# Attention over pairs of key blocks: 64-row rotary matmuls, two row-sum accumulators, scores one pair ahead

### What does this kernel compute?

```python
BATCH, SEQ, N_HEADS, NOPE_DIM, ROPE_DIM, V_DIM, KV_LORA = 2, 8192, 4, 128, 64, 128, 128
q = (rms_norm(c_q, g_cq) @ w_uq).reshape(B, S, N_HEADS, 192)        # 128 plain + 64 rotary
kv = (rms_norm(c_kv, g_ckv) @ w_ukv).reshape(B, S, N_HEADS, 256)
k_nope, v = kv[..., :128], kv[..., 128:]
k = concatenate([k_nope, broadcast(k_pe)], -1)                      # one rotary key for all heads
q, k = rms_norm(q, g_q), rms_norm(k, g_k)
...                                                                 # rotation of the last 64
s = einsum('bqhd,bkhd->bhqk', q, k) / sqrt(192)
s = where(k_pos <= q_pos, s, -1e30)
o = einsum('bhqk,bkhd->bqhd', softmax(s), v)
```

### What was edited?

Key blocks are taken two at a time. The rotary keys of an even block lie on the upper 64 partitions of `KrT`, those of the odd block after it on the lower 64; `QrT` holds one copy on both halves, without zeros. Each rotary score is a matmul over 64 rows, on the upper or the lower half of the array, into a bank of its own. In a pair, the two plain scores are issued first, then the masks, then the two rotary ones. The scores of the next pair are issued before the exponentials of the current one. Even and odd blocks are added into separate accumulators, four `racc` tiles instead of two, and `finish_head` sums eight row-sum matmuls instead of four.

```diff
-    QrT = A("QrT", [128, 2, 4, 512], BF16)
+    QrT = A("QrT", [128, 4, 512], BF16)
...
-    S.op("pool", lambda e: e.memset(QrT[:], 0.0), (), [QrT])
...
-        cp("act", KrT[hp:hp + 64, col0:col0 + 512].rearrange("p (a b) -> p a b", a=4), ptk[hp:hp + 64, 0:4, :],
-           [bk[7]], [KrT])
+        for hf in range(2):
+            cp("act", KrT[hf * 64:hf * 64 + 64, G * 256:(G + 1) * 256].rearrange("p (a b) -> p a b", a=2),
+               ptk[hf * 64:hf * 64 + 64, hf:4:2, :], [bk[7]], [KrT])
...
-            cp("act", QrT[0:64, 0, :, s * 128:(s + 1) * 128], ptn[0:64, 4:8, :], [bk[4 + par]], [QrT])
-            cp("act", QrT[64:128, 1, :, s * 128:(s + 1) * 128], ptn[64:128, 4:8, :], [bk[4 + par]], [QrT])
+            cp("act", QrT[:, :, s * 128:(s + 1) * 128], ptn[:, 4:8, :], [bk[4 + par]], [QrT])
...
-        racc = [A("racc0", [128, 512], F32), A("racc1", [128, 512], F32)]
+        racc = [A("racc%d" % i, [128, 512], F32) for i in range(4)]
...
-                mm(bk[6].h[:, s_ * 4 + hh:s_ * 4 + hh + 1], racc[hh % 2][:, s_ * 128:(s_ + 1) * 128], ones_f[:],
-                   True, True, [racc[hh % 2], ones_f], [bk[6]], sig=(s_ == 3))
+                for i_ in range(2):
+                    rc_ = racc[2 * (hh % 2) + i_]
+                    mm(bk[6].h[:, s_ * 4 + hh:s_ * 4 + hh + 1], rc_[:, s_ * 128:(s_ + 1) * 128], ones_f[:],
+                       i_ == 0, i_ == 1, [rc_, ones_f], [bk[6]], sig=(s_ == 3 and i_ == 1))
...
+            def s_pair(p, ip):
+                c0 = c0_of(2 * p)
+                r = 2 * p - 16 * m
+                pss = [bk[(2 * ip) % 4], bk[(2 * ip + 1) % 4]]
+                for i in range(2):
+                    kb = 2 * p + i
+                    mm(pss[i].h[:, c0:512], KcT[:, kb * 128:(kb + 1) * 128], QpT[:, h, c0:512], True, False, [QpT],
+                       [pss[i]], sig=False)
+                if r >= 0:
+                    for i in range(2):
+                        midx = ((r // 4) % 2) * 4 + ((r + i) % 4)
+                        mm(pss[i].h[:, c0:c0 + 128], idb[:], maskb[:, midx, :], False, False, [idb, maskb], [pss[i]],
+                           sig=False)
+                for i in range(2):
+                    mm(pss[i].h[:, c0:512], KrT[64 * i:64 * i + 64, p * 128:(p + 1) * 128],
+                       QrT[64 * i:64 * i + 64, h, c0:512], False, True, [QrT], [pss[i]])
+
+            s_pair(0, it // 2)
+            for p in range(nk // 2):
+                if p + 1 < nk // 2:
+                    s_pair(p + 1, it // 2 + 1)
+                for i in range(2):
+                    kb = 2 * p + i
+                    c0 = c0_of(kb)
+                    ps = bk[it % 4]
+                    ptb = pt[it % NPT]
+                    act(ptb[:, c0:512], ps.h[:, c0:512], AF.Exp, [ps, zerob], [ptb], scale=rstdk[:, kb, h:h + 1],
+                        bias=zerob[:])
+                    if kb < 2:
+                        cp("dve", racc[2 * (h % 2) + i][:], ptb[:], [ptb], [racc[2 * (h % 2) + i]])
+                    else:
+                        rc = racc[2 * (h % 2) + i]
+                        tt("dve", rc[:, c0:512], rc[:, c0:512], ptb[:, c0:512], ALU.add, [rc, ptb], [rc])
+                    mm(po.h[:, c0:512], Vp[:, kb, :], ptb[:, c0:512], kb == 0, kb == nk - 1, [ptb], [po],
+                       sig=(kb == nk - 1))
+                    it += 1
+                    if h > 0 and kb == 5:
+                        finish_head(h - 1)
+                    if m == 0 and kb % 3 == 2:
+                        wepi_consume()
```

More of the change, by code:

```diff
@@ L669, in kv_back_b @@
         yield
-        hp = 0 if G < 8 else 64
-        col0 = (G % 8) * 512
-        cp("act", KrT[hp:hp + 64, col0:col0 + 512].rearrange("p (a b) -> p a b", a=4), ptk[hp:hp + 64, 0:4, :],
-           [bk[7]], [KrT])
+        for hf in range(2):
+            cp("act", KrT[hf * 64:hf * 64 + 64, G * 256:(G + 1) * 256].rearrange("p (a b) -> p a b", a=2),
+               ptk[hf * 64:hf * 64 + 64, hf:4:2, :], [bk[7]], [KrT])
         job_consume()
@@ L973, in build_program @@
             po = bk[4 + h % 2]
[L974 to L990, removed]
             def c0_of(kb):
```

### Where does the old version spend its time?

One profiled execution on the slowest core, in us unless ns is written; L12 is line 12 of the kernel. 1 busy time (PEld: TensorE's weight loads), 2 busy tenths in 40 slices (PEclk: granted clock), 3 DMA queues, 4 the chain that ended last, 5 costly groups with the idle time before them and its releaser, 6 DMA issues.

```text
span 1698.3 us, 22578 instructions; the slowest of 8 cores (1692.3 to 1698.3 us)
## 1 busy us (share of the span) xinstructions
PE 1101.1 (65%) x5973; PEld 572.1 (34%) x6060; DVE 952.5 (56%) x1560; ACT 964.3 (57%) x1668; POOL 89.8 (5%) x144
## 2 busy tenths in 40 slices
PE   0254556454786743898674478887764488988775
PEld 0243445322443321444332242333332243333332
DVE  5476777546662326477332557777223657777632
ACT  0465577542583434388444437887444258988644
POOL 1023233300000000000000000000000000000000
PEclk9967677665887866899796789998886589999888
DMA  2556554010241110000012000000111000000011
GB/s 68 159 188 222 185 180 141 17 48 0 77 147 57 43 62 1 1 1 1 32 57 74 1 1 1 1 1 25 35 41 62 1 1 1 1 1 1 32 41 40
DMA packets 27148, 87.05 MB, mean 51 GB/s; under 512 B 4464, under 2 KB 7792, under 8 KB 27024
## 3 DMA queue, kind: packets, MB, share of 16 engines
q1 hardware_dynamic: 27024, 85.61, 15.1%
HBM read 77.21 MB, written 8.39 MB: 50 GB/s over the span
## 4 chain that ended last, share of the span: by engine, by line
DVE 31%; PE 27%; ACT 19%; issue 14%; DMA 6%; DVEq 1%; ACTq 1%; SPq 1%; POOL 0%; POOLq 0%
PE bk L382 24%; DVE racc L352 15%; ACT pt L349 5%; DMA xt<-x_kv 3%; PE bk L389 3%; ACT gt L349 2%; DMA xo<-x_own 2%; ACT e L349 2%; DVEq L157 1%; DVE ssqkn L379 1%; ACT sjk L349 1%; ACT x1b L349 1%; DVE sq L352 1%; ACT sj L349 1%; ACT sqj L349 1%
## 5 line engine op out<-in xcount | busy, mean ns | idle before, releaser
L349 ACT ACTIVATE pt<-bk,zerob,rstdk 128x512 bf16<-128x512 f32 (+3 forms) x640 | 432.5, 716 | 67.5 <-PE bk L382 22.9
L352 DVE TENSOR_TENSOR racc<-racc,pt 128x512 f32<-128x512 f32 (+3 forms) x624 | 380.6, 610 | 114.2 <-DVE racc L352 59.0
L382 PE MATMUL bk<-pt,Vp 128*128 128x512 bf16 (+3 forms) x629 | 221.5, 352 | 56.6 <-ACT pt L349 46.3
L382 PE MATMUL bk<-QrT,KrT 128*128 128x512 bf16 (+3 forms) x634 | 230.4, 363 | 1.7 <-issue 0.8
L382 PE MATMUL bk<-QpT,KcT 128*128 128x512 bf16 (+3 forms) x621 | 224.5, 362 | 4.9 <-ACT rbc L349 3.7
L382 PEld LDWEIGHTS bk<-pt,Vp 128*128 128x128 bf16 x640 | 62.4, 97 | 232.4 <-issue 224.6
L382 PE MATMUL bk<-xTh,w_own 128*128 128x260 bf16 (+1 forms) x768 | 122.1, 324 | 5.8 <-ACT ccs L367 4.2
L382 PEld LDWEIGHTS bk<-xTh,w_own 128*128 128x128 bf16 x768 | 78.6, 103 | 48.9 <-issue 9.0
L382 PE MATMUL bk<-w_o,idb 128*128 128x512 bf16 x244 | 87.7, 519 | 2.0 <-issue 1.8
L349 ACT ACTIVATE sqj<-xt 128x1024 bf16<-128x1024 f32 x64 | 67.3, 1052 | 34.4 <-DMA xt<-x_kv 30.9
L382 PEld LDWEIGHTS bk<-QrT,KrT 128*128 128x128 bf16 x640 | 63.7, 100 | 65.6 <-issue 9.8
(11 more groups left out here) (189 smaller groups left out, 1662.5 us busy)
## 6 DMA issues: line engine op xcount, KB each, us to landing
xt<-x_kv SPq DMA_DIRECT2D x64, 512.0 KB, 4.8
xo<-x_own SPq DMA_DIRECT2D x16, 512.0 KB, 4.3
xr<-x_own SPq DMA_DIRECT2D x16, 512.0 KB, 4.2
out_own<-outst SPq DMA_DIRECT2D x16, 512.0 KB, 3.0
wst<-w_in SPq DMA_DIRECT2D x8, 752.0 KB, 6.3
wst_b<-w_in SPq DMA_DIRECT2D x8, 752.0 KB, 5.4
wst<-w_o SPq DMA_DIRECT2D x8, 512.0 KB, 4.1
wst<-w_plg SPq DMA_DIRECT2D x8, 512.0 KB, 4.0
```

The costliest lines, as they stand in the source:

```text
L349: return S.op("act", lambda e: e.activation(**kw), reads, writes, sig)
L352: return S.op(eng, lambda e: e.tensor_tensor(out=out_, in0=in0, in1=in1, op=op), reads, writes)
L382: return S.op("pe", lambda e: e.matmul(out_, lhsT=lhsT, rhs=rhs, start=start, stop=stop), reads, writes, sig)
```

### How long did it take before?

| What | Value |
|---|---|
| median of three runs | 1700.28 us |
| the three runs | 1697.98, 1702.66, 1700.28 us |
| span of the profiled execution, slowest core | 1698.3 us (it has no time besides) |
| spans of the eight cores | 1692.3 to 1698.3 us |
| mean granted TensorE clock, by core | 0.814 to 0.822 |
| TensorE matmuls busy | 1101.1 us, 65% |
| ScalarE busy | 964.3 us, 57% |
| VectorE busy | 952.5 us, 56% |
| DMA | 87.05 MB, mean 51 GB/s |

### Faster or slower?

The kernel now needs 1.5% less time.

The changed kernel takes 1674.4 us, median of four runs (1672.5 to 1677.4), against 1700.7 us before, median of four: a ratio of 0.985 with a 95% interval of 0.983 to 0.987. That is 26 us, where 66 us were forecast. Runs in which the cores of one die were granted a lower clock, and took longer for it, count in the medians given in this document but not in its ratios and intervals.

The account below looks back on a forecast made before the run. Dependent VectorE adds bound attention; two accumulators would leave 0.71 us a block. Savings of 69 us (full-width) and 15 us (narrow), less 16 us for head changes, net 68 us; with a little off for clock, 1635 us, range 1592 to 1690.

Parts of the forecast that it names:

- That dependence sets the pace: VectorE adds into one accumulator: each waits 0.17 us beyond 0.69 us of work, so full-width adds start 0.86 to 0.87 us apart.
- 448 full-width blocks: Attention, all heads: 0.155 us off each full-width key block, 69 us saved.
- 192 narrow blocks: Attention, blocks below full width: the same 0.17 us off each, giving perhaps 15 us.
- About 1.3 us with the halves overlapping and 1.5 us without: Pair loop from exponential through value and four score matmuls to the next pair, against 1.73 us for two blocks before.
- 0.71 us a block: Pace taken for full-width blocks of the changed kernel, 0.155 us less than before.
- the 0.4 us of hand-overs: Estimated waits between engines within the pair loop, some 0.4 us, part of its 1.3 or 1.5 us.
- "About 1 us" for each head change: Four more row-sum matmuls and a longer fill at each of 16 head changes, a cost of 16 us.
- A little for stretches at the lower clock: Small unsized allowance for lower clock, taken off the net gain of 68 us.
- The way to a slower kernel: 64-row matmuls neither overlap nor follow smoothly, or the clock drops: about 1850 us at worst; chance of slower 0.15.

### Why the forecast had the sign and not the size

**What caused the measured time.** The forecast was 1635 us; the change brought the kernel from 1700.7 to 1674.4 us, 26 us where 66 were forecast. Two accumulators used in turn are the whole gain: put alone into the kernel before, they brought it to 1626.6 us, a ratio of 0.955, and the attention, counted from the first to the last exponential of each of the four stages, from 513 to 445 us. The rest of the change took 45 us of that back, to 490 us. Giving the rotary matmuls of the changed kernel 128 rows again, so that they no longer overlap, gave 466 us of attention and 1655.3 us in all; so the halves cost about 24 us of attention, and the order by pairs, with halves set aside, about 21 us. What it is in the order by pairs that costs this was not taken apart. The eight row-sum matmuls behind each finished head are a cost too: four in their place brought the changed kernel to 1654.6 us. But most of the idle time behind them is not in the 45 us, since the kernel with the accumulators alone has the eight as well, and ScalarE stood idle behind them for 1.04 us there and for 1.35 us in the changed kernel.

**That dependence sets the pace: right.** The forecast held that each add waits 0.17 us beyond its 0.69 us for the add before it, and that this sets 0.865 us a block. With two accumulators and nothing else, value matmuls started 0.67 us apart; with pairs and halves but one accumulator, adds stood 0.86 to 0.87 us apart again and the kernel took 1708.5 us, no faster than before.

**Where the forecast's sum went wrong.** VectorE's adds set the pace before, so the terms can be compared by the starts of the adds (sums over all heads, medians of the eight cores). Two terms failed, the price of a block and, by more, that of a head change.

| us | forecast | before | changed | measured difference |
|---|---|---|---|---|
| 448 full-width blocks | -69 | 391 | 348 | -44 |
| 192 narrow blocks | -15 | 114 | 107 | -6 |
| from a head's last add to the next head's first | +16 | 7 | 27 | +20 |

The full-width row also holds what the row sums cost inside the first blocks of the next head. By this count the attention won 30 us and by the exponentials 23 us, because the last add ended 2.5 us after the last exponential of a stage before and 0.4 us after it now.

**"About 1.3 us with the halves overlapping and 1.5 us without", and 0.71 us a block: this step failed.** Those are the forecast's times for a pair of blocks. Two pairs took 2.92 us with the overlap, 1.46 us a pair or 0.73 us a block, and 2.82 us without it: the overlap was to save 0.2 us a pair and cost 0.05 us. The 0.02 us a block above the forecast are about 10 us for 448 blocks. The forecast counted passes of TensorE and took an overlapped pair for one pass less; the 0.4 us of hand-overs in its sum came from no row. But at each change between 128 and 64 rows the next weights were loaded only when their matmul started, not behind the one before: the first rotary matmul came 0.310 us after the plain score instead of 0.215 us, and the value matmul 0.319 us after that. The overlap's gain on TensorE shrank to 0.014 us a pair, and the first exponential of the pair, which needs just one of the two scores, got it 0.095 us later. The two steps from pair to pair, where this exponential waits, took 1.57 us together against 1.47 us without the overlap, and the steps within a pair were the same. That the late load is what delays the matmul is read from their starts and not shown by itself. On the packing of small matmuls the Trainium skill, in "TensorE: Matmul & The Clock Gate", section "The mechanism", says that a load of weights overlaps running matmuls only where the row groups differ. The trace agrees for the changes of form, where the rows of both overlap and the load waited; between matmuls of all 128 rows it does not, as there each load ran 0.21 us ahead of its own matmul. The same section of the Trainium skill also has loads into a background weight buffer pulled ahead, which would allow that. The same page of the Trainium skill, in the section "Why this matters for your kernels", has the starts of packed matmuls at most 4 ns apart; the trace agrees with 3 ns.

**"About 1 us" for each head change, 16 us in all: this step failed by more.** Before, the adds lagged and ran on from one head into the next: in the last three stages 0.21 us from the start of a head's last add to the start of the next one's first. In the changed kernel that takes 2.1 us, and the first ten adds of the new head, among which the row sums fall, take 9.5 us where ten steady ones take 7.3 us. At the first head change of the last stage VectorE's lines are these, before and then after (the new head's first add is a copy, CAST):

```profile
1444.67 0.29 DVE L352 TENSOR_TENSOR racc<-racc,pt 128x128 f32<-128x128 f32 x1 [0.17 <-DVE racc L352]
1444.88 0.42 DVE L368 CAST racc<-pt 128x512 f32<-128x512 bf16 x1
...
1431.72 0.64 DVE L352 TENSOR_TENSOR racc<-racc,pt 128x128 f32<-128x128 f32 x2 [0.47 <-ACT pt L349]
1434.17 0.43 DVE L368 CAST racc<-pt 128x512 f32<-128x512 bf16 x1 [1.80 <-ACT pt L349]
```

With the slower first adds, that is about 4 us at each of these nine head changes, some 37 us together, where the forecast had 9 us for them. The row sums are one part: they took TensorE 1.84 us and left ScalarE idle for 1.35 us. They had been taken for four small matmuls more, hidden like the four before. These had been hidden only because VectorE lagged: pairs with one accumulator and four row sums left ScalarE idle for 0.46 us there and still ran at the pace of the adds. Once VectorE no longer lagged, they lay on the path. The kernel with four of them was 20 us faster, and the ten first adds took 8.0 us; ScalarE's idle time accounts for 11 us. That the clock gives the rest is likely, since TensorE was granted 1.2 GHz for 26 us of its attention instead of 50 us, and not shown by itself.

**"A little for stretches at the lower clock": probably too small, and the clock is part of the halves' price.** TensorE was granted 1.2 GHz for 54 us of the attention before and for 50 us in the changed kernel. Before, VectorE set the pace and such a stretch could cost little; now it lies on the path. With 128-row rotary matmuls it was 16.5 us, and with the accumulators alone 18 us. The eight row sums, which all three kernels have, are thus not enough to bring the low clock about. In the last stage, 13 full-width plain-score and value matmuls of the changed kernel ran over 0.5 us, against 3 in the same kernel with 128-row rotary matmuls. How much of the 24 us of the halves is this and how much the later first score stays open; at the full clock, two pairs differ by 0.10 us, which for 448 full-width blocks is 11 us.

**Narrow blocks, 15 us: too large.** From the start of the first narrow block to that of the last one of each head, summed, exponentials took 131 us before and 111 us after. But before, they also waited there for the backlog of full-width adds. By the adds themselves the narrow blocks won 6 us.

**The side of the risk.** The way to a slower kernel had been named as halves that neither overlap nor follow smoothly, or a clock that falls on them. They did overlap, which hid most of it; with two accumulators and single 64-row matmuls that never overlap, the case came in full and beyond, at 2036 us.

### What carries over to other kernels?

When one accumulator makes each add wait for its own result, a second one is the cheap cure: try it alone, before reordering anything around it. When two half-height matmuls are to share the array, price the pair from the matmul before it to the one after it, and ask which of the two results is waited for first: here the overlap ended both later than the first would have ended, and lost 0.05 us a pair. And once the slowest engine is relieved, look for work that its lag had hidden, here the change from one head to the next with its row sums.

### What was not expected of the hardware?

Single 64-row matmuls between 128-row ones kept the granted clock at 0.50 for 80 us while the trace shows TensorE busy all of it; another head of the same stage and core, with the same instructions, was granted 1.00. What separates the two is not shown. In that kernel the third stage took 265 us on all eight cores, twice the 131 us with 128 rows. Pairs of overlapped halves did this far less: the last stage of the changed kernel was granted 0.97.
